# A two-layer decoder step on eight cores: one common order of steps, or steps divided by engine with written orders and banks

**Trace summary.** One profiled execution on the slowest core, in us unless ns is written; L12 is line 12 of the kernel. 1 busy time (PEld: TensorE's weight loads), 2 busy tenths in 40 slices (PEclk: granted clock), 3 DMA queues, 4 the chain that ended last, 5 costly groups with the idle time before them and its releaser, 6 DMA issues.

```text
span 4299.3 us, 66802 instructions; the slowest of 8 cores (4283.4 to 4299.3 us)
## 1 busy us (share of the span) xinstructions
PE 4095.1 (95%) x22256; PEld 1950.0 (45%) x22256; DVE 2631.4 (61%) x3255; ACT 1787.5 (42%) x3166; POOL 1004.3 (23%) x1381
## 2 busy tenths in 40 slices
PE   6899998999999999999999999999999999989998
PEld 3454454454444444444444444444444444444443
DVE  2647576557566476665576465674756656665657
ACT  2226464237443253523443254542634235442444
POOL 0003332006310053100530023220421005320153
PEclk9999999999999999999999999999999999999999
DMA  8567644475672222032243222112225222212221
GB/s 167 133 138 157 142 124 94 115 158 125 156 189 92 101 91 76 33 97 106 75 117 111 81 98 96 50 60 79 91 98 144 72 107 78 77 42 83 101 82 64
DMA packets 108384, 440.83 MB, mean 103 GB/s; under 512 B 12880, under 2 KB 28496, under 8 KB 84944
## 3 DMA queue, kind: packets, MB, share of 16 engines
q0 software_dynamic: 63136, 296.01, 26.4%
q1 hardware_dynamic: 29648, 69.25, 5.6%
q10 hardware_dynamic: 15264, 71.31, 4.3%
HBM read 426.93 MB, written 95.62 MB: 122 GB/s over the span
## 4 chain that ended last, share of the span: by engine, by line
PE 80%; DVE 8%; issue 6%; ACT 3%; DMA 2%; DVEq 0%; POOL 0%; ACTq 0%; another core or an unknown queue 0%; POOLq 0%
PE ps L671 53%; PE ps L882 15%; PE ps L701 8%; DVE x_tok L1131 2%; DVE x_tok L1382 1%; PE ps L863 1%; PE ps L723 1%; ACT tb L965 1%; DMA wr<-wpk 1%; DMA xT<-xpT 1%; DVE tw L1227 1%; DVE gvst L1212 1%; DVE tw L1256 1%; PE ps L713 1%; PE ps L638 0%
## 5 line engine op out<-in xcount | busy, mean ns | idle before, releaser
L671 PE MATMUL ps<-xT,wr 128*128 128x512 bf16 (+1 forms) x12816 | 2641.0, 364 | 105.5 <-ACT xT L925 33.2
L671 PEld LDWEIGHTS ps<-xT,wr 128*128 128x128 bf16 x12816 | 1196.4, 98 | 1460.5 <-issue 168.2
L1027 ACT ACTIVATE tw<-ps,prm 128x1024 f32<-128x1024 f32 (+1 forms) x448 | 458.4, 1024 | 610.1 <-PE ps L671 608.1
L1402 DVE SCALAR_TENSOR_TENSOR tw<-ps,prm,tw 128x1023 f32<-128x1023 f32 (+1 forms) x448 | 471.5, 1053 | 320.3 <-ACT fcl L1043 138.1
L882 PE MATMUL ps<-ar 128*128 128x512 bf16 x2904 | 635.5, 380 | 6.8 <-DVE cs L1410 6.8
L997 ACT ACTIVATE tb<-ps,prm 128x1024 bf16<-128x1024 f32 (+1 forms) x200 | 216.1, 1080 | 702.7 <-PE ps L671 702.6
L1404 DVE SCALAR_TENSOR_TENSOR tw<-ps,prm,tw 128x1022 f32<-128x1022 f32 (+1 forms) x448 | 471.7, 1053 | 47.5 <-DVE tw L1402 0.9
L1466 POOL DMA_DIRECT2D wr<-wscr x198 | 110.8, 560 | 1557.1 <-PE ps L701 707.7
L1519 POOL TENSOR_TENSOR ar<-tw 128x1024 bf16<-128x1024 f32 (+1 forms) x224 | 424.2, 1896 | 179.0 <-ACT tw L1058 175.6
L882 PEld LDWEIGHTS ps<-ar 128*128 128x128 bf16 x2904 | 284.1, 98 | 348.4 <-issue 12.2
L1343 DVE TENSOR_TENSOR tw<-ps,tb 128x1024 f32<-128x1024 f32 (+1 forms) x136 | 158.0, 1162 | 372.7 <-PE ps L701 372.3
(11 more groups left out here) (135 smaller groups left out, 2951.8 us busy)
## 6 DMA issues: line engine op xcount, KB each, us to landing
wr<-wscr POOLq DMA_DIRECT2D x108, 1024.0 KB, 5.2
wr<-wscr POOLq DMA_DIRECT2D x72, 768.0 KB, 4.6
wr<-wpk POOLq DMA_DIRECT2D x36, 1024.0 KB, 11.1
wscr<-wr ACTq DMA_DIRECT2D x36, 1024.0 KB, 7.1
wr<-wpk POOLq DMA_DIRECT2D x24, 768.0 KB, 8.4
wscr<-wr ACTq DMA_DIRECT2D x24, 768.0 KB, 7.7
ar<-wdscr POOLq DMA_DIRECT2D x12, 1536.0 KB, 8.1
x_tok<-xp SPq DMA_DIRECT2D x32, 512.0 KB, 4.9
```

What stands on the lines that cost most here:

```text
L671: r = e.matmul(ps[:, b + h // 512, 0:m], lhsT=W[:, kc, c0:c0 + 128], rhs=self.xT[:, kc, t0 + h:t0 + h + m], start=(kc == 0), stop=(kc == 7))
L1027: e.activation(c, P, AF.Identity, bias=self.p_fcb(l, col), scale=self.p_fcw(l, 2, col)).then_inc(*sg("act_up").up(s))
L1402: e.scalar_tensor_tensor(c[:, 1:n], P[:, 0:n - 1], w1, c[:, 1:n], ALU.mult, ALU.add).then_inc(*sg("dve_tap1").up(s))
```

**Timings so far.**

| what | value |
|---|---|
| measured times, 3 runs | 4300.71, 4663.89 and 4938.05 us |
| span of the profiled execution, slowest core | 4299.3 us |
| TensorE busy | 4095.1 us (95%) |
| VectorE busy | 2631.4 us (61%) |
| ScalarE busy | 1787.5 us (42%) |
| GpSimd busy | 1004.3 us (23%) |
| chain that ended last, by engine | PE 80%, DVE 8%, issue 6%, ACT 3%, DMA 2% |
| granted TensorE clock, cores 0 to 7 | 0.985 to 0.988 |

**Reference program.**

```python
D_MODEL, SEQ, DEPTH = 1024, 2048, 2       # BATCH 16, DEC_BATCH 128, DEC_SEQ 8
def token_mixer(x, ...):
    h = x @ w_in                            # [q | k | v | gMLP u | gMLP v | conv B | conv C | conv h]
    attn = swa_attend(q, kk, vv, ...)       # 8 heads, 2 kv heads, 128-query blocks, window 128,
                                            # exp, ALiBi bias and mask, learned sinks
    gv = layer_norm(gv, gmlp_ln_g, gmlp_ln_b)
    gm = gu * (tril(gmlp_ws) @ gv + gmlp_bs)            # 128-position chunks, 4 groups
    scv = sb * causal_dwconv(sc * sh, mixconv_w, past)
    gates = sigmoid(x @ w_gate + b_gate)
    merged = gates[0] * (attn @ p_attn) + gates[1] * (gm @ p_gmlp) + gates[2] * (scv @ p_conv)
    return merged @ w_o
def conv_ffn(x, ...):
    c = causal_dwconv(x @ w_up, conv_w, past) + conv_b
    a, g = split(c)                         # 2816 each
    return (silu(g) * a) @ w_down
for l in range(DEPTH):
    x = layer_norm(ALPHA * x + token_mixer(x), ln1_g[l], ln1_b[l])
    x = layer_norm(ALPHA * x + conv_ffn(x), ln2_g[l], ln2_b[l])
```

**Change tried.** The functions that made the order are gone. Five written lists take their place: one for each layer of the first group, one for the second layer of all later groups, one for the first layer of the second group, and one for that of the third and fourth. Each step that several engines shared is divided into one word for each engine, so that an engine's part can stand elsewhere in the list than TensorE's: `fm` (products) and `fe` (eviction), `as`, `ax` (exp) and `am` (mask product), `pv` and `pn`, `atr` and `atc`, `tr` and `trc`, `gv`, `gvb`, `gvr` and `gvn`, `gm` and `gmn`, `gate` and `gte`, `br` and `brm`, `wo` and `wor`, `lst` and `lsq`, `up`, `upe` and `upt`, `dn` and `dnr`, `xsc` and `xadd`. The two key tiles of attention (`as` 0 and 1) are steps of their own. A number behind `@` is the PSUM bank. `<` and `>` put a word into the layer before or after. ScalarE's scaling and GpSimd's addition of ln2's beta stand in the merge and not in the mixer. The probabilities and the attention outputs lie in rows 16 to 23 of the activation tile `ar` and not in `tb`; their sizes and types stay.

```diff
+PLAN[3, 0] = """
...
+ucin kvd:1 kv:3@4 kvd:2 kv:4@5 kvd:3 kv:5@0 kvd:4 kv:6@1 kvd:5 kv:7@7 kvd:6 fm:gu:0:AB@2 kvd:7 wload:4 kve:7 xload:7
+as:0:0@4 fe:gu:0:AB as:0:1@0 gv:0@6 ax:0:0 as:1:0@2 am:0:0 ax:0:1 as:1:1@4 gv:1@7 gvb:0 ax:1:0 am:0:1 fm:gu:1:AB@0
+gvr:0 am:1:0 ax:1:1 gvn:0 am:1:1 pv:0@2 gvb:1 fe:gu:1:AB as:2:0@4 gv:2@6 pn:0 gvr:1 ax:2:0 gvn:1 as:2:1@0 fm:gu:2:AB@2
...
+fm:sh:3:AB@2 wload:8 atc:7 gate:0:0:AB@6 wload:9 fe:sh:3:AB mst lnload:0 cv:3:AB ucout br:0:0:AB@0 gte:0:0:AB
+gate:0:1:AB@4 brm:0:0:AB br:0:1:AB@2 gte:0:1:AB gate:1:0:AB@6 brm:0:1:AB wload:10 br:1:0:AB@0 gte:1:0:AB gate:1:1:AB@4
...
+wor:0 lst:0:0 lsq:0:0 wo:2@4 wor:1 lst:0:1 lsq:0:1 lnm:0:0 wo:3@2 wor:2 lst:0:2 lsq:0:2 lnm:0:1 tr:1:0@6 wo:4@0
+trc:1:0 wor:3 lst:0:3 lsq:0:3 lnm:0:2 tr:1:1@7 wo:5@4 trc:1:1 wor:4 tr:1:2@2 lst:0:4 lsq:0:4 lnm:0:3 wo:6@0 trc:1:2
...
     def take(self, s, n, freed):
-        if s[0] in ("gate", "br", "up") and s[1] == 0 and s[-1] in ("S", "AB") and not (s[0] == "up" and s[3] % 11 > 7):
-            free = [6, 7] if s[-1] == "S" else [0, 2, 4]
-        else:
-            free = range(0, 8, 2) if n == 2 else range(8)
-        b = min(free, key=lambda i: max(self.bank_at[i:i + n]))
+        b = self.plan_bank[s]
...
-    def att_set(self, g, t):
-
-        return 4 * (self.att_tiles(g).index(t) % 2)
+    def prob_row(self, g, t):
+
+        return 20 + 2 * (self.att_tiles(g).index(t) % 2)
+
+    def blk(self, g, t, i):
+
+        return self.ar[:, self.prob_row(g, t) + i // 2, (i % 2) * 512:(i % 2) * 512 + 512]
+
+    def prob(self, g, t, ci):
+
+        return self.ar[:, self.prob_row(g, t) + ci, 0:1024]
+
+    def at_buf(self, t):
+
+        return self.ar[:, 16 + 4 * (t % 2):20 + 4 * (t % 2), 1024:1152]
...
-    def steps_mixer(self, g, l):
...
-        late = [("xadd", g, l - 1, 1, t) for t in T] if l else []
-        while pr or at:
-            for lane in (pr, at):
-                if lane:
-                    o += lane.pop(0)
-            if late and len(pr) % 2:
-                o.append(late.pop(0))
...
+    def from_plan(self, text, g, l):
+
+        cur, out = 2 * g + l, []
+        for word in text.split():
+            word, _, bank = word.partition("@")
+            d = {"<": -1, ">": 1}.get(word[0], 0)
...
+            if there:
+                out.append(s)
+                if bank:
+                    self.plan_bank[s[:-1] if k == "dn" else s] = int(bank)
+        return out
+
     def make_order(self):
...
+                o += self.from_plan(PLAN[(3, 0) if l == 0 and g > 1 else (min(g, 1), l)], g, l)
+        o += self.from_plan(PLAN[3, 0], NG, 0)
...
+            elif k == "ax":
+                _, g, l, t, ci = s
+                u = ("as",) + s[1:]
+                e.wait_ge(*sg("pe_as").at(u))
+                if (g, l) == (0, 0):
+                    e.wait_ge(*sg("dve_wst").at(1))
+                if self.att_two_before(g, t) is not None:
+                    e.wait_ge(*sg("pe_pv").at(("pv", g, l, self.att_two_before(g, t))))
+                self.table(e, LN_EXP)
+                e.activation(self.prob(g, t, ci), self.pss(self.bank[u], 1024), AF.Exp,
+                             scale=0.125).then_inc(*sg("act_exp").up(u))
```

More of the change, by code:

```diff
@@ new lines @@
+cy:21:a:B prod:20:B cy:21:g:B silu:21:B dn:1:0:1 prod:21:B dn:1:1:1 dnr:1:0:1 dn:1:2:2@0 lst:1:0 dnr:1:1:1 lsq:1:0
+lst:1:1 lnm:1:0 lsq:1:1 dn:1:3:2@4 yout:0 dnr:1:2:2 lst:1:2 lsq:1:2 lnm:1:1 dn:1:4:2@6 dnr:1:3:2 lst:1:3 lsq:1:3
+lnm:1:2 dn:1:5:2@2 dnr:1:4:2 lst:1:4 lsq:1:4 lnm:1:3 >xload:0 yout:1 dn:1:6:2@0 dnr:1:5:2 lst:1:5 lsq:1:5 lnm:1:4
+>xload:1 yout:2 dn:1:7:2@4 dnr:1:6:2 lst:1:6 lsq:1:6 lnm:1:5 >xload:2 yout:3 dn:1:8:2@6 dnr:1:7:2 lst:1:7 lsq:1:7
+lnm:1:6
+"""
+PLAN[1, 0] = """
+fm:q:0:A@2 xload:3 <dnr:1:8:2 <yout:4 <lst:1:8 fm:q:1:A@3 fe:q:0:A <lnm:1:7 <lsq:1:8 fm:q:2:A@2 fe:q:1:A <lnm:1:8
@@ L309, in att_tiles, with parts @@
         return [0, 1, 2, 3, 8, 4, 5, 6, 7] if g == 0 else list(range(8))
-    def att_set(self, g, t):
-        return 4 * (self.att_tiles(g).index(t) % 2)
+    def prob_row(self, g, t):
[6 more added lines that the diff above has]
+        return self.ar[:, 16 + 4 * (t % 2):20 + 4 * (t % 2), 1024:1152]
+    def parts(self, g, t):
+        return [1] if self.first_p(g) and t == 0 else [0, 1]
     def att_two_before(self, g, t):
@@ L318, in att_two_before @@
         return self.att_tiles(g)[n - 2] if n >= 2 else None
-    def steps_mixer(self, g, l):
[L321 to L364, removed]
-        late = [("xadd", g, l - 1, 1, t) for t in T] if l else []
-        while pr or at:
-            for lane in (pr, at):
-                if lane:
-                    o += lane.pop(0)
-            if late and len(pr) % 2:
-                o.append(late.pop(0))
[L372 to L463, removed]
-            o += col(j, "a", "AB") + sample(j - 1, 2)
-            for jj, p in late:
-                o += self.glu(g, l, jj, p)
-            o += col(j, "g", "AB") + sample(j - 1, 2)
-            late = [(j, "AB")]
-            if hf == 0:
-                o += [("xadd", g, l, 0, t) for t in ([n - 2] if n < 8 else T[6:])]
-        if g == 0:
-            o += [("se", g, l, 6 * hf + 5)] + ([("sffl", g, l, 7)] if hf == 0 else [])
-        for p in ("A", "B"):
-            o += col(J[9], "a", p) + sample(J[8] if p == "A" else J[10], 1)
-            for jj, pp in late:
-                o += self.glu(g, l, jj, pp)
-            o += col(J[9], "g", p) + sample(J[10], 1) + col(J[10], "a", p) + sample(J[10], 1) + self.glu(g, l, J[9], p)
-            o += col(J[10], "g", p) + sample(J[10], 1)
-            late = [(J[10], p)]
-        assert not S
-        o += sample(J[10], 0)
-        return o, sum([self.glu(g, l, jj, pp) for jj, pp in late], [])
@@ L484, in steps_down @@
-    def steps_down(self, g, l, hf, late):
-        o, T = [], self.tiles(g)
-        o += [("dn", g, l, hf, 0, 0)] + late + [("dn", g, l, hf, 1, 0)]
-        if hf == 1 and l == L - 1 and g + 1 < NG:
-            o += [("xt", g + 1, "A"), ("xt", g + 1, "B")]
-        if g == 0:
-            o += [("wdb", g, l, hf)]
-        prev = None
-        for t in T:
-            o += [("dn", g, l, hf, t, 1 if t < 2 else 2)]
-            if hf == 1:
-                o += [("lst", g, l, 1, t)]
-                if prev is not None:
-                    o += self.norm2(g, l, prev)
-                prev = t
-                if l < L - 1:
-                    o += [("tr", g, l + 1, 0, t - 3)] if t >= 3 else []
-        if hf == 1:
-            o += self.norm2(g, l, prev)
-        return o
@@ L505, in norm2 @@
-    def norm2(self, g, l, t):
-        o = [("lnm", g, l, 1, t)]
-        if l == L - 1:
-            o += [("yout", g, t)]
-            if g + 1 < NG and t in self.tiles(g + 1):
-                o += [("xload", g + 1, t)]
-        return o
-    def steps_layer(self, g, l, nxt):
-        o = self.steps_mixer(g, l)
-        o += [("lnload", g, l, 0)]
-        if g == 0:
-            o += [("sffl", g, l, 0), ("sffl", g, l, 1)]
-        o += self.steps_merge(g, l)
-        o += [("wd", g, l, 0)]
-        o += self.steps_out(g, l)
-        up, late = self.steps_up(g, l, 0)
-        o += up
-        o += [("lnload", g, l, 1)]
-        o += self.steps_down(g, l, 0, late)
-        o += [("wd", g, l, 1)]
-        up, late = self.steps_up(g, l, 1)
-        o += up
-        if nxt:
-            o += [("gprep",) + nxt]
-        o += self.steps_down(g, l, 1, late)
-        if self.last_p(g):
-            o += [("fst", g, l)]
-        return o
@@ L551, in piece_of @@
         return []
+    def from_plan(self, text, g, l):
[3 more added lines that the diff above has]
+            d = {"<": -1, ">": 1}.get(word[0], 0)
+            k, *rest = word.lstrip("<>").split(":")
+            rest = tuple(int(r) if r.lstrip("-").isdigit() else r for r in rest)
+            if k in ("wload", "wback"):
+                s = (k, rest[0] + 33 * cur)
+                there = s[1] < len(self.pieces) and (k == "wload" or s[1] < 66)
+            elif k in ("xt", "xload", "yout"):
+                s = (k, g + d) + rest
+                there = s[1] < NG and not (s[1] > 0 and rest[0] in ("S", 8))
+            elif k in ("tabE", "wst"):
+                s, there = (k,), True
+            else:
+                s = (k,) + divmod(cur + d, 2) + rest
+                there = cur + d < 2 * NG
+                if s[1] > 0:
+                    tile = rest[-1] if k in LAST_TILE else rest[0] if k in ("as", "ax", "am") else rest[1] if k in ("dn", "dnr") else 0
+                    there = there and tile != 8 and "S" not in rest and k not in ("sck", "ucin_s", "sffl", "se", "fsts", "wdb")
+                if k in ("mst", "fst"):
+                    there = there and (self.last_p(s[1]) or (k == "mst" and s[1] == 0))
+                if k in ("as", "ax", "am") and rest == (0, 0):
+                    there = there and not self.first_p(s[1])
+            if there:
[3 more added lines that the diff above has]
+        return out
```

(170 more changed lines are left out.)

460 lines of the change are left out of this document (435 added, 25 removed).

**Outcome.** Run time went down by 2.8%.

The changed kernel takes 0.9721 of the time before, 95% interval 0.9698 to 0.9745. Its four times are 4178.54, 4183.89, 4667.83 and 4775.55 us; executions in which the cores of a die were granted a lower clock are left out of every ratio and comparison here, which leaves the first two (mean 4181.2 us) against about 4300 us before. The gain is about 120 us; 78 had been forecast.

What follows compares the result with a forecast made beforehand. TensorE, busy 95% of the span, was taken to bound the kernel. Start 5, short waits 65, beta additions 3 and clock 5 made 78 us off 4299, or about 4221 us, range 4165 to 4285.

Steps and rivals of the forecast that it cites:

- TensorE bounds the kernel, and all that can be won is its 204 us of idle time and the clock: Whole span: TensorE busy 95% (4095.1 us), so a new order can win only about 204 us and what the clock returns.
- 5 us back at the start: First 108 us, where TensorE waits for first transfers: 5 us of 38 us idle taken back, transfer order unchanged.
- 55% of some 120 us of short waits, 65 us: Mixer and layout changes: issuing products one or two steps earlier and evicting later hides some 55% of about 120 us.
- the three waits that the forecast went by: Copy of transposed tiles 33.2 us, first group's masked probabilities 22.1, VectorE's normalisation ahead of attention values 19.7; together 75 us.
- The 22.1 us: TensorE's wait in the first group, read by the forecast as one for masked probabilities, which divided steps address.
- The beta additions leave the mixer: 3 us: GpSimd's additions, 2.4 us each, move from VectorE's densest work in the mixer to beside the merge: 3 us gained.
- The clock gives 5 us: Fewer pauses mean fewer stretches under the full clock, like the first at 0.92: another 5 us gained.
- The probabilities' new place changes nothing: Attention probabilities: their new place changes no instruction's size; no term in the sum.
- The feared way to a slower time: Too rigid written orders let a late step hold banks, merge and up-projection too: 12 us more per layer, about 4395 us.

**Why the prediction was right in direction and short by a third.**

The forecast was 4221 us (4165 to 4285); the kernel took 4181 us, 0.9721 of before, so faster by over 2%, which had been given 0.42; a change within 2% had been held likelier, at 0.53.

**The main cause.** Each engine got its own written turns in the mixer, so that it no longer stands at a product that is still running while work for it lies ready. With TensorE's new order and banks kept and only the other engines' parts put back behind their products, in seven of eight mixers, the kernel took 4269.7 us, 89 more than the change's 4181.2. With only VectorE's parts put back it took 4266 to 4275 us, with only ScalarE's 4302 to 4317, no faster than before. The 89 us are what the turns are worth under this TensorE order and with these banks; what they would be worth under the old ones was not run. The other parts of the gain are the beta work, 28 us, and the stages from the output product to the up-projection, 17.5 us between the two profiles; no run took this last part alone, but the waits for copies of transposed tiles, most of which stood there, fell from 33.2 to 8.7 us. The three make 134 us and not 120. So TensorE's new order without the turns gained nothing in the mixer; that it is itself worse, by 14 us, is only what this sum leaves over.

**"TensorE bounds the kernel, and all that can be won is its 204 us of idle time and the clock"**: right. The idle time by stage fell by 92 us (190.9 to 98.6, medians over the cores summed over passes) and the stages by 115; the other 23 us are shorter busy time, with the same products at a higher clock.

**"5 us back at the start"**: 3 us too much, and small. The first mixer went from 188.0 to 185.9 us, with its idle time at 55.0 and 55.9; the wait for the first weights, 19.1 us, is 19.2. This is the largest idle stretch, and the change did not reach it.

**"55% of some 120 us of short waits, 65 us"**: the mechanism was right and the sum near. Idle time of TensorE outside the first mixer fell by about 93 us, of which the beta work accounts for some 20 (mixer idle 93.6 us with it back, 73.3 without); that leaves 73 for the forecast's 65. The split was less good, and partly luck: the three waits that the forecast went by fell further than 55% (for copies of transposed tiles 33.2 to 8.7 us, for what it took for masked probabilities 22.1 to 2.7, for the gating normalisation 19.7 to none listed), and new ones came, the longest 8.2 us. The 22.1 us were read wrongly: their line (L1204 before, `tb<-ps,att_s`) is VectorE's normalisation of the attention output, though the waits do lie in the first group.

**"The beta additions leave the mixer: 3 us"**: the step that failed most, at a ninth of its size. With scaling and addition put back the kernel took 28 us more; in the kernel before, moving them alone gave 22 us. The forecast took an addition of 2.4 us, on a GpSimd that is 23% busy, for nearly free, and left out the scaling on ScalarE. But VectorE's operations on two tiles in SBUF, the on-chip memory, stood still while such an addition ran: the mask product, 0.69 us, took up to 2.85 us when one was under way, and all that began under one ended 0.55 us after it. Gating normalisation (0.75 us, up to 2.62) and gating product (0.69, up to 2.73) were stretched alike, and in the kernel before they had 24 of the 27 us lost so. These results go into products of TensorE or hold a bank for which it waits. That the addition costs time there is shown by the runs, 15 to 17 us; that it does so through these stretched operations alone is argued. In the merge the same collisions happen and cost nothing: about 35 us are added to VectorE's operations in the four second-layer merges, and the merges of the six later passes take 120.9 us before and after. Timeline of the merge after the change:

```profile
1818.14 2.35 POOL L1735 TENSOR_TENSOR x_tok<-x_tok,lnbc 128x1024 f32<-128x1024 f32 x1 [2.41 <-ACT x_tok L1252]
1818.87 2.70 DVE L1586 TENSOR_TENSOR tw<-tw 128x1024 f32<-128x1024 f32 x1
1822.72 1.23 DVE L1583 TENSOR_TENSOR tw<-ps,tb 128x1024 f32<-128x1024 f32 x1 [1.15 <-PE ps L925]
```

The addition of branches took 2.70 us where its median is 1.23 (the longest took 3.81), and VectorE still had to wait 1.15 us for TensorE afterwards. The Trainium skill, page "SBUF — State Buffer", section "Who interferes with whom", says it as a rule: a VectorE instruction with two SBUF inputs contends with a GpSimd instruction that reads SBUF, and the ports that the two share are an exclusive lock. This case's trace agrees (2.02 us for a 0.69 us product, with its end tied to the addition's). The other 11 to 17 us of the beta work are ScalarE's part: in each second-layer mixer eight or nine scalings of 1.15 us ahead of exponentials and evictions.

**"The clock gives 5 us"**: too low; about 23. The median of the cores' mean granted clock rose from 0.987 to 0.993, and in the fourth mixer the stretch at 0.96 before, with 11.6 us idle, is at 1.00 with 1.7 us idle. With one engine's parts put back behind their products the later mixers were at 0.94 to 0.97 again. A short wait was thus paid once in full as idle time and again in part as slower products: 92 us less idle time brought 23 us more. Some 8 of the 23 go with the beta work (28 us, of which 20 idle time), which leaves 15 for the forecast's 5. The Trainium skill, page "TensorE: Matmul & The Clock Gate", Part 1, names two levels, 1.2 and 2.4 GHz, set by how busy TensorE has been; 0.96 and 1.00 as means of a stretch agree with a mix of the two.

**"The probabilities' new place changes nothing"**: the mask product takes 686 ns by median against 692 before. The move was not tried alone, so what it was worth is not shown.

**The feared way to a slower time** (written turns too rigid, banks held in merge and up-projection) did not come: the stages outside the mixer of the six later passes are within 2 us each.

**What to carry to other kernels.**

Where TensorE is over 90% busy and its waits are many and short, look at what the engine it waits for was standing at: an engine that walks a common list waits at the first step that is not ready, and the next one, long ready, is what TensorE needs. Give every engine its own turns, and all of them together: with only VectorE's turns free (and that of ScalarE's reciprocal root) the kernel lost 127 us, more than the whole gain of 120, and with only ScalarE's free it lost 89. GpSimd work that reads SBUF should stand beside a stage where VectorE has slack, since here it held VectorE's operations on two SBUF tiles to its end, however idle GpSimd looked. A maximum far above the median of one instruction is the sign of it. And where the granted clock of a stretch is below 1, count some part of a removed wait on top: here a quarter.

**What the runs showed of the hardware.**

```profile
1808.00:1815.50 7.50, 4.80 (x26) 1.91 (x24) 5.31 (x7) 3.32 (x6) 2.35 (x1) 1.00 0.01 3
1815.50:1822.30 6.80, 5.46 (x33) 3.09 (x34) 6.15 (x9) 1.58 (x2) 2.44 (x1) 0.50 0.01 2
```

- Putting ScalarE's parts back alone was worse (mean 4308.7 us) than putting back ScalarE's and VectorE's together (4269.7 us). By the cores that had the full clock around them, some 33 of the 39 us lie in the six later mixers, with 15 to 16 us idle in each against 10 to 12. TensorE's waits for the attention normalisation and for the gating bias addition, 19.4 and 28.4 us over the last five mixers of one core in the former, are 0.2 us and none listed in the latter. That the reciprocal root stayed in its written place in the former alone may have a part in it; this was not tried.
